# Turns of table tiles spread between the adds of the output projection, six of them moved behind the second norm

## What was changed

In each layer the number of turns between the projection's start and the norm goes from 26 to 20, and that behind the norm, beside the query projection, from 34 to 40. Ahead of the norm the turns stood as nine in front of each group of four adds and one behind each add; now they stand as two before each of the first four adds, nine before the fifth and one before each of the last three. GpSimd's program follows `TURN_OUT`: it issues the loads and stores of the turns in the same order as before, and the load of the keys, which stands between its two calls of `turn_late`, comes after 20 of them.

```diff
-TURN_IN, TURN_SAMPLE, TURN_CHUNK, TURN_OUT, TURN_QUERY = 52, 8, 8, 26, 34
+TURN_IN, TURN_SAMPLE, TURN_CHUNK, TURN_OUT, TURN_QUERY = 52, 8, 8, 20, 40
+TURNS_BY_TILE = (2, 2, 2, 2, 9, 1, 1, 1)
...
                 turned = 0
                 for g in range(2):
                     own.restart()
-                    for r in range(turned, turned + 9):
-                        turn_late(r)
-                    turned += 9
                     for m in range(RING):
+                        for r in range(turned, turned + TURNS_BY_TILE[g * RING + m]):
+                            turn_late(r)
+                        turned += TURNS_BY_TILE[g * RING + m]
                         dve.wait_ge(pj, tile0 + NT + 1 + g * RING + m + 1)
                         X = two(xT[:, g * RING + m, :])
                         own.then(tt(X, X, halves(2 * m), ALU.add))
                         dve.sem_inc(x_mid, 1)
                         dve.sem_inc(pj_free, 1)
-                        turn_late(turned)
-                        turned += 1
```

## The program it belongs to

```python
def layer(x, pos, state, w):
    ...
    mix = jnp.concatenate([y_ssd, y_ret, y_lru], axis=-1).astype(x.dtype)
    x = x + mix @ w_out                                  # output projection, 2048 -> 1024
    x = x + peer_ffn(rmsnorm(x, n2).astype(x.dtype), wq, keys, u_tab, v_tab)

def block(xb):                                           # inside peer_ffn
    q = (xb @ wq).reshape(tb, PEER_HEADS, 2, PEER_HALF)  # query projection
    s = jnp.einsum('thcn,hckn->thck', q, keys).astype(jnp.float32)
    s_top, i_top = lax.top_k(s, PEER_TOPK)
    ...
    act = jax.nn.gelu(jnp.einsum('td,ted->te', xb, u_tab[idx]).astype(jnp.float32), approximate=False)
    return jnp.einsum('te,ted->td', (gate * act).astype(xb.dtype), v_tab[idx])
```

## The kernel as it stood

| what | before |
|---|---|
| time, median of 3 runs | 4259.23 us (4258.9 to 4259.69) |
| the profiled execution's own time | 4268.97 us |
| its span | 4267.2 us |
| granted TensorE clock, mean | 0.956 |
| PE busy (matmul) | 4014.8 us, 94% |
| DVE busy | 2695.2 us, 63% |
| POOL busy | 1670.5 us, 39% |
| L1193, the turns, on DVE | x240, 293.7 us busy, 1237 ns each; 469.8 us idle before them, 322.2 of it until a load from `u_tab` had landed |
| load of a tile, `AR<-u_tab` by POOL | x248, 512 KB, 6.4 us to landing |

### Profiler output for the unedited kernel

One profiled execution on the slowest core, in us unless ns is written; L12 is line 12 of the kernel. 1 busy time (PEld: TensorE's weight loads), 2 busy tenths in 40 slices (PEclk: granted clock), 3 DMA queues, 4 the chain that ended last, 5 costly groups with the idle time before them and its releaser, 6 DMA issues. The chain is left out here.

```text
span 4267.2 us, 46948 instructions
## 1 busy us (share of the span) xinstructions
PE 4014.8 (94%) x17030; PEld 3023.0 (71%) x17030; DVE 2695.2 (63%) x5494; ACT 648.0 (15%) x1103; POOL 1670.5 (39%) x1926
## 2 busy tenths in 40 slices
PE   8999888999999998999999997889999999989997
PEld 6877767865556666888878776778655566668886
DVE  4843373379999983454557424643899999834444
ACT  1200340021112320000012004301111123200000
POOL 2421114423333454666434211144233334546662
PEclk9987899999999999999999888999999999999999
DMA  6964219968888998999779632299688889989996
GB/s 241 338 230 158 76 51 329 332 223 324 303 307 297 371 389 328 366 374 378 304 252 334 209 131 74 85 318 342 239 317 298 310 309 370 392 327 373 372 380 229
DMA packets 399144, 1213.72 MB, mean 284 GB/s; under 512 B 43024, under 2 KB 125040, under 8 KB 398320
## 3 DMA queue, kind: packets, MB, share of 16 engines
q0 software_dynamic: 202880, 689.81, 44.9%
q1 hardware_dynamic: 142128, 474.39, 30.2%
q10 hardware_dynamic: 53952, 47.19, 3.3%
HBM read 974.27 MB, written 236.97 MB: 284 GB/s over the span
## 5 line engine op out<-in xcount | busy, mean ns | idle before, releaser
L866 PE MATMUL PS<-hT,AR 128*128 128x392 f32 x4096 | 1373.0, 496 | 7.8 <-issue 4.1
L866 PEld LDWEIGHTS PS<-hT,AR 128*128 128x128 f32 x4096 | 778.0, 192 | 564.8 <-issue 14.7
L907 PE MATMUL PS<-AR 128*128 128x264 f32 x4096 | 922.5, 389 | 32.8 <-DMA AR<-v_tab 32.8
L644 PE MATMUL PS<-hT,ring 128*128 128x260 f32 x3840 | 894.8, 397 | 17.9 <-DVE hT L1170 10.5
L907 PEld LDWEIGHTS PS<-AR 128*128 128x128 f32 x4096 | 783.2, 191 | 172.0 <-issue 27.6
L644 PEld LDWEIGHTS PS<-hT,ring 128*128 128x128 f32 x3840 | 759.4, 199 | 146.0 <-issue 12.1
L1193 DVE STREAM_TRANSPOSE AR<-AR 128x1024 f32<-128x1024 f32 x240 | 293.7, 1237 | 469.8 <-DMA AR<-u_tab 322.2
L564 POOL DMA_INDIRECT AR<-v_tab,AR x312 | 349.1, 1119 | 567.0 <-DVE AR L1538 504.9
L1538 DVE SCALAR_TENSOR_TENSOR AR<-AR 128x1024 f32<-128x1024 f32 x308 | 395.2, 1283 | 25.7 <-DMA AR<-v_tab,AR 8.8
L1569 DVE TENSOR_TENSOR AR<-AR 128x264 f32<-128x264 f32 x256 | 93.9, 428 | 502.2 <-DMA AR<-hidden 502.2
L463 POOL DMA_DIRECT2D AR<-u_tab x248 | 141.4, 572 | 645.7 <-DVE AR L1193 538.5
(11 more groups left out here) (268 smaller groups left out, 3483.9 us busy)
## 6 DMA issues: line engine op xcount, KB each, us to landing
AR<-u_tab SPq DMA_DIRECT2D x64, 2048.0 KB, 12.8
AR<-v_tab SPq DMA_DIRECT2D x64, 2048.0 KB, 11.9
AR<-u_tab POOLq DMA_DIRECT2D x248, 512.0 KB, 6.4
u_rows<-AR POOLq DMA_DIRECT2D x448, 256.0 KB, 6.2
ring<-w SPq DMA_DIRECT2D x152, 512.0 KB, 6.4
hidden<-AR SPq DMA_DIRECT2D x64, 784.0 KB, 15.4
gates<-AR ACTq DMA_DIRECT2D x12, 2816.0 KB, 34.0
AR<-gates SPq DMA_DIRECT2D x64, 528.0 KB, 12.9
```

The lines of the kernel that those rows point to most:

```text
L644: last = mm(PS[:, 2 * b + h, 0:HALF], ring[:, s, k, :], src[:, k0 + k, hs(h)], start=(first and k == 0), stop=(final and k == 7), skip_gro ...
L866: last = mm(PS[:, i % 4, 0:SIDE], U[j % 2][:, e, k, :], hT[:, k, T - SIDE:T], start=(k == 0), stop=(k == KT - 1))
L907: last = mm(PS[:, d, 0:DENSE], V[b][:, e, d * 128:(d + 1) * 128], W[b][:, e, :], start=(i == 0 and e == 0), stop=(i == NTG - 1 and e == TG ...
```

## A guess before measuring

VectorE's chain, with turns paced by their transfers, was taken to set the dense stage: 13.3 us in layer 0 and about 12 in layer 1, plus about 1 us a layer, 4259.2 + 27 = 4286 us, between 4270 and 4298.

## On the chip

Run time went up by 0.76%.

The changed kernel takes 4295.13 us, median of 5 runs (4288.18 to 4306.83), beside 4259.69 us of the kernel before (4258.9 to 4273.91). The ratio is 1.0076, with a 95% interval of 1.0052 to 1.0099: it is slower by 22 to 42 us. Its profiled execution took 4288.18 us, the fastest of the five, with a span of 4286.4 us and a granted clock of 0.955; the profile before is of an execution some 9 us above its median. One of the 19 executions of the kernel before that stand beside the experiments took 11726.97 us at a granted clock of 0.571, and the ratios are of the others.

What follows compares the result with a forecast made beforehand.

Steps and rivals of the forecast that it cites:

- TensorE's gain in the output projection: Ahead of the projection's second group TensorE's idle time goes: query projection some 9.3 us earlier in layer 0, 19.7 us both layers.
- if kept: Condition on TensorE's 19.7 us; the strongest contrary way, where TensorE keeps them, gives 4239.5 us; chance of faster 0.07.
- The moved turns: Behind the norm, 40 turns at 3.76 us end at 891.5, delaying the choice 13.3 us in layer 0, about 12 in layer 1.
- the second load of the dense table: It now starts while turns still run beside the query projection and should slow them by about 1 us a layer.
- a longer wait in the dense stage: TensorE, already waiting 13.3 us for choices in layer 0, waits longer instead of keeping its gain; the stage ends later by VectorE's delay.
- The step that was mis-sized: The dense stage ends later by VectorE's delay at the choice of experts: 13.3 us in layer 0, about 12 in layer 1.

## Review

### Why the prediction was right, and what its terms measured

The prediction was 4286 us, in a range of 4270 to 4298, and slower; the kernel took 4295.13 us. The direction and the mechanism held; the size was 9 us low by the medians and 5 us by the ratio, and the term that was short was what follows the start of the choice of experts.

The main cause of the outcome: moving six turns of table tiles a layer behind the second norm lets VectorE finish its turns, and so begin the choice of experts, 12.8 us (layer 0) and 11.9 us (layer 1) later, and the dense stage on TensorE waits for that choice. The kernel became 32 us slower (22 to 42, by the ratio), and in the traces the last of the dense stage's three waits for the choice ends 15.6 us and 16.0 us later in the two layers. What shows it: a kernel like the changed one, in which VectorE does 28 of the 73 steps of the first choice in its idle time between turns, took 4261.68 us, beside 4262.81 us of the kernel before on the same chip (ratio 1.0000, 0.9987 to 1.0013), though its turns, its transfers and TensorE's work were those of the changed kernel. And the loss grew with the move: with twelve turns a layer behind the norm instead of six the kernel took 4351.33 us.

- TensorE's gain in the output projection, said to be 9.3 us in layer 0 and 19.7 us in both: right in kind, a little small. From the start of the projection to the norm's sums layer 0 took 115.0 us instead of 126.0 us, and layer 1 114.3 us instead of 126.9 us, 23.7 us less in all. In layer 0, 9.34 us of it is the wait that vanished, and 1.7 us is that the matmuls themselves take 115.14 us in one run instead of 58.27 + 58.60 us around a gap, with a granted clock of 0.98 instead of 0.97 and 0.96.
- The prediction gave TensorE those 19.7 us only "if kept", and they were not kept. With the same spread of turns between the first adds, but no turn moved behind the norm, the kernel took 4266.34 us beside 4262.81 us before (ratio 1.0004, 0.9990 to 1.0019).
- The moved turns, said to cost six times 3.76 us a layer less what the earlier norm gives, 13.3 us in layer 0 and about 12 us in layer 1, and 1 us a layer more because the second load of the dense table falls beside turns: 27 us in all. The choice began 12.8 us and 11.9 us later, 24.7 us in all. In layer 0 the turns took up again 1.7 us earlier than the prediction had it, counted from the start of the projection, and the 40 of them took 3.79 us each, which is 1.2 us more than at 3.76 us. No run shows whether the second load is what slowed them. With six turns moved and the old order among the adds the kernel took 4320.85 us (ratio 1.0149): the move costs by itself, 64 us. So the spread of turns among the adds, worth nothing with 26 turns ahead of the norm, is worth 26 us (by the traces and the medians) to 31 us (by the ratios) once six are moved. With 26 turns VectorE's own turns set when the norm begins. With 20 VectorE waits for TensorE's last products, in layer 0 of the old order 4.75 to 5.89 us before each of the last four adds, so TensorE's gap lies on the path.
- TensorE's gain was said to turn into a longer wait in the dense stage, and it did: its waits for the choice went from 24.8 us to 41.8 us in the whole launch, and those on ScalarE, which itself waited for the choice, from 3.7 us to 28.6 us. Together that is 41.9 us more.
- The step that was mis-sized: the prediction let the dense stage end later by VectorE's delay at the start of the choice and no more, 27 us in all. From there to TensorE's third and last wait for the choice the layers took 350.7 us and 351.8 us instead of 347.9 us and 347.7 us, 2.8 us and 4.1 us more. Nearly all of that is one wait. VectorE's first use of a gathered table row waited 3.74 us for its transfer in layer 0 and 3.6 us in layer 1 before, and 6.49 us and 7.6 us after. With these 6.9 us the delay is 31.6 us, against 32 us (22 to 42) by the ratio.

The rows that show the last point, VectorE in layer 0, before (L1528) and after (L1527):

```profile
942.16 1.22 DVE L1528 CUSTOM_DVE_ANT_0 AR<-AR 128x1024 f32<-128x1024 f32 x1 [3.74 <-DMA AR<-u_rows,AR]
951.27 1.23 DVE L1527 CUSTOM_DVE_ANT_0 AR<-AR 128x1024 f32<-128x1024 f32 x1 [6.49 <-DMA AR<-u_rows,AR]
```

and the issues ahead of it, after:

```profile
938.25 0.37 SPq L407 DMA_DIRECT2D AR<-u_tab  x1
938.78 0.39 SPq L433 DMA_DIRECT2D hidden<-AR  x1
944.05 1.04 POOL L565 DMA_INDIRECT AR<-u_rows,AR  x1 [56.62 <-DVEq L1499]
```

A 2 MB load of the dense table is issued 5.8 us before the first gather; before the change the nearest one came 12.3 us ahead of it (925.36 and 937.70). Such a load takes 12.8 us to landing (the median before). Both layers of all six traces go the same way. Where the load was issued 10.1 to 19.2 us ahead of the gather (the kernel before, the one with the spread and no turn moved, and the one with the choice begun early), the first use waited 3.6 to 3.9 us. Where it was issued 4.2 to 5.8 us ahead (the changed kernel and those with six turns moved in the old order and with twelve moved), it waited 6.5 to 8.35 us, the longest where the two were closest. That the gather lands later beside the load would explain the longer wait. The Trainium skill's page "DMA: Bandwidth & Descriptors" (Issuing engines are not separate DMA queues) says that transfers issued by different engines run on the same 16 DMA engines and interleave. The rows agree in so far as the wait grows as the two come closer. No run changed this distance by itself, so this part is argued and not shown.

One thing stays open. The measured ratios of the two kernels with the larger losses (4320.85 us and 4351.33 us) lie 6 to 7 us above what the traces give, with the account inside the intervals; one profiled execution a kernel does not say whether something is missing. The two profiled spans of the change itself differ by only 19.2 us, and the stages say why. Up to the first output projection the trace after took 601.15 us instead of 607.65 us, and from the end of the third wait for the choice in layer 0 to the output projection of layer 1 it took 1490.5 us instead of 1497.4 us. The change touches neither stretch. With 0.9 us more behind the third wait of layer 1 that makes 31.6 - 6.5 - 6.9 + 0.9 = 19.1 us.

### What to carry to other kernels

When filler work of one engine (here the turns, which only have to be done some time in the layer) stands in another's way, ask first which engine's chain ends the stage, and then when the filler itself is done: a wait removed from TensorE was worth nothing here while VectorE's filler set when the norm and the choice began, and 26 to 31 us once VectorE had to wait for TensorE ahead of the norm. Filler that is paced by transfers costs the time of its transfers (here 3.76 to 3.87 us a turn, 1.25 us of it busy), so moving it behind a norm adds that time to whatever is queued behind it, and its full buffers wait while the norm runs. The idle time between such turns (near the end, 4.9 us of every 7.5 us here) is where the work queued behind them can go: 28 steps of the choice put there took the changed kernel from a ratio of 1.0076 to one of 1.0000.

### What the runs showed of the hardware

- A gap in TensorE's work cost more here than its length, because the granted clock was at the lower of its two levels for a few us behind it. Before the change TensorE had worked at a granted clock of 1.00 (2.4 GHz) up to the gap of 9.34 us; the clock was 0.70 in the gap, 0.50 (1.2 GHz) from 675.25 to 679 us, when work had begun again, and 1.00 from 681 us on. Four us at half the clock cost about 2 us, an estimate from these rows. The 512 matmuls of a projection took 116.7 to 117.5 us in the four projections with the gap and 114.4 to 115.1 us in the eight without it, in all six traces.
- The same shows in the dense stage. In the kernel with twelve turns moved TensorE stood for 32.89 us; the granted clock was 0.64 from 930 to 940 us, 0.50 from 950 to 965 us, and 1.00 again from 967 us on, 4 us after its work resumed at 963.20. Under the change, with waits of 6.44 us and 4.70 us, the 448 dense matmuls ahead of the first result of the choice took 59.87 + 86.04 + 7.74 = 153.65 us in layer 0; in the kernel before, without such waits, they took 147.71 us and 149.40 us in the two layers. This did not set the time, since TensorE still had to wait 12.3 us for the choice behind them.
- The pace of a turn changed little with what ran beside it: in layer 0 behind the norm 3.76 us with 34 of them, 3.79 us with 40, some of which ran beside the first dense products, 3.82 us with 40 and the old order ahead of the norm, and 3.87 us with 46 ((916.50 - 738.64) / 46).
